# A list-scheduled hybrid decoder layer on eight cores: new SyncE durations and a transfer lane for the megabyte states in the build-time plan

## What was changed

Only numbers and nodes of the plan change. SyncE's steps get longer durations (0.1 us before for most, 0.35 to 3.0 us now). The megabyte transfers of the sample states, which were delays of 5 or 6 us after their issue, become steps of their own on a lane `'dma'` of the plan, which does one at a time, 5.0 us each; the loads of `w_out` (`wo`) and of the mixed rows (`mixg`) get 11.0 us each there. A later load waits in the plan for the issue of the one before it, no longer for its 5 us. What is computed, the buffers, the semaphores and the sizes of the transfers stay; the order of issues and instructions is what the scheduler makes of the new numbers.

```diff
@@ plan_dense
-        p.add(S, ('hst', n), 0.1, r, ...)
+        p.add(S, ('hst', n), 0.45, r, ...)
...
-        p.add(S, ('ft', u, j), 0.2, r, [(A, ('ft', u, j))])
+        p.add(S, ('ft', u, j), 1.0, r, [(A, ('ft', u, j))])
...
-    p.add(S, ('spill', u), 0.1 * len(w), period(u, 1) - 50, [(A, ('sils', u))])
+    p.add(S, ('spill', u), 0.75 * len(w), period(u, 1) - 50, [(A, ('sils', u))])
@@ plan_gdn: gbc 0.1 -> 0.55, nto 0.1 -> 0.4, ub 0.1 -> 0.6, rbl and pbl 0.1 -> 0.45, gst 0.1 -> 0.35, mix 0.1 -> 0.4
-        p.add(S, ('rpo', u, a), 0.2, r, w)
+        p.add(S, ('rpo', u, a), 1.25, r, w)
@@ plan_ssm: gbs 0.1 -> 0.6, hend 0.1 -> 0.4, ym 0.1 -> 0.7
@@ plan_start: norm 0.1 -> 0.35, grow 0.3 -> 1.8
@@ plan_sample_gdn
-    p.add(S, ('sin',), 0.6, r, DEND + [(S, ('spill', 7), 2.0)])
+    p.add(S, ('sin',), 3.0, r, DEND + [(S, ('spill', 7), 2.0)])
     for h in range(8):
-        w = [(S, ('stl', h - 1), 5.0)] if h else [(S, ('sin',))]
+        w = [(S, ('stl', h - 1))] if h else [(S, ('sin',))]
         if h >= 3:
-            w.append((S, ('sts', h - 3), 6.0))
-        p.add(S, ('stl', h), 0.1, r, w)
+            w.append(('dma', ('sts', h - 3), 1.0))
+        p.add(S, ('stl', h), 0.9, r, w)
+        p.add('dma', ('stl', h), 5.0, r, [(S, ('stl', h), 1.0)])
...
-    p.add(S, ('snto',), 0.1, r, [(V, ('snt', 0)), (V, ('snt', 1))])
+    p.add(S, ('snto',), 0.6, r, [(V, ('snt', 0)), (V, ('snt', 1))])
...
-            w = [...] if i else [(S, ('stl', h), 6.0), (V, ('sqk', g))] + (...)
+            w = [...] if i else [('dma', ('stl', h), 1.0), (V, ('sqk', g))] + (...)
...
-        p.add(S, ('sts', h), 0.1, r, [(V, ('su', h, 3))])
+        p.add(S, ('sts', h), 0.4, r, [(V, ('su', h, 3))])
+        p.add('dma', ('sts', h), 5.0, r, [(S, ('sts', h), 1.0)])
...
-            p.add(S, ('smix', g), 0.1, r, [(A, ('str', g))])
-
-    w = [(V, ('sf5', 1)), (S, ('sts', 7), 6.0), (S, ('sts', 6), 6.0), (S, ('sts', 5), 6.0)]
+            p.add(S, ('smix', g), 2.0, r, [(A, ('str', g))])
+
+    w = [(V, ('sf5', 1))] + [('dma', ('sts', h), 1.0) for h in (5, 6, 7)]
     for q in range(4):
         p.add(L, ('wo', q), 1.2, r + 50, w if q == 0 else [(L, ('wo', q - 1))])
+        p.add('dma', ('wo', q), 11.0, r + 50, [(L, ('wo', q), 1.0)])
-    p.add(S, ('mixg',), 0.2, ...)
+    p.add(S, ('mixg',), 0.6, ...)
+    p.add('dma', ('mixg',), 11.0, r + 50, [(S, ('mixg',), 1.0)])
@@ plan_sample_ssm: hnl, hns and their use by sht the same way
-        w = [(S, ('hnl', b - 1), 5.0)] if b else DEND
+        w = [(S, ('hnl', b - 1))] if b else DEND
...
-            w.append((S, ('hns', b - 3), 6.0))
-        p.add(S, ('hnl', b), 0.1, r, w)
+            w.append(('dma', ('hns', b - 3), 1.0))
+        p.add(S, ('hnl', b), 0.7, r, w)
+        p.add('dma', ('hnl', b), 5.0, r, [(S, ('hnl', b), 1.0)])
...
-        p.add(S, ('symo', g), 0.1, r + 1, [(V, ('sym', g))])
+        p.add(S, ('symo', g), 2.0, r + 1, [(V, ('sym', g))])
```

More of the change, by code:

```diff
@@ L273, in plan_dense @@
         r = period(u - 1, 1 if un[0] == 'g' and j == 2 else 0) + 61 + j
-        p.add(S, ('hst', n), 0.1, r, [(P, ('fs', *FMO[n - 2]))] if n >= 2 else [(S, ('norm', 12))])
+        p.add(S, ('hst', n), 0.45, r, [(P, ('fs', *FMO[n - 2]))] if n >= 2 else [(S, ('norm', 12))])
         w = [(P, ('fm', u, j, nc_ - 1, 3)), (S, ('hst', n), 3.0)]
@@ L353, in plan_gdn @@
                 w.append((S, ('grow', 1), 3.0))
-            p.add(S, ('gbc', u, tg), 0.1, r, w)
+            p.add(S, ('gbc', u, tg), 0.55, r, w)
             w = [(A, ('silu', u, 0, a))]
@@ L383, in plan_gdn @@
             p.add(V, ('nt', u, tg), 0.7, r + 1, w)
-            p.add(S, ('nto', u, tg), 0.1, r, [(V, ('nt', u, tg))] + ([(S, ('ub', u - 1, a), 4.0)] if u else []))
+            p.add(S, ('nto', u, tg), 0.4, r, [(V, ('nt', u, tg))] + ([(S, ('ub', u - 1, a), 4.0)] if u else []))
         prev = (u, 0) if a else (u - 1, 1)
@@ L388, in plan_gdn @@
             w.append((V, ('base16', *prev, 3)))
-        p.add(S, ('ub', u, a), 0.1, r, w)
+        p.add(S, ('ub', u, a), 0.6, r, w)
         w = [(S, ('ub', u, a), 3.5)]
@@ L408, in plan_gdn @@
                 w.append((P, ('lv', u, tg - 2, 64, 'P') if tg >= 2 else ('lv', u - 1, tg + 2, 64, 'P')))
-            p.add(S, ('rbl', u, tg), 0.1, r, w)
+            p.add(S, ('rbl', u, tg), 0.45, r, w)
             w = [(S, ('rpo', u, a), 4.0)]
@@ L414, in plan_gdn @@
                 w.append((V, ('norm', 16)))
-            p.add(S, ('pbl', u, tg), 0.1, r, w)
+            p.add(S, ('pbl', u, tg), 0.45, r, w)
             p.add(P, ('vt', u, tg), 0.45, r + 3, [(A, ('silu', u, 1, a)), (A, ('lnk', u, a))], 'R', (A, ('vt', u, tg)))
@@ L484, in plan_gdn @@
         if a:
-            p.add(S, ('gst', u), 0.1, r + 15, [(V, ('up', u, 15))])
+            p.add(S, ('gst', u), 0.35, r + 15, [(V, ('up', u, 15))])
             for tg in (2, 3):
@@ L505, in plan_gdn @@
                 p.add(A, ('tr', u, tg), 0.7, r + 15, [(P, ('tr', u, tg))])
-                p.add(S, ('mix', u, tg), 0.1, r + 15, [(A, ('tr', u, tg))])
+                p.add(S, ('mix', u, tg), 0.4, r + 15, [(A, ('tr', u, tg))])
     if last:
@@ L538, in plan_ssm @@
             w.append((V, ('me', v, 2 * (pp + 2) + 1)))
-        p.add(S, ('gbs', u, pp), 0.1, r, w)
+        p.add(S, ('gbs', u, pp), 0.6, r, w)
     for pp in range(8):
@@ L598, in plan_ssm @@
     p.add(A, ('hend', u), 0.4, r + 5, [(P, ('hend', u))])
-    p.add(S, ('hend', u), 0.1, r + 5, [(A, ('hend', u))])
+    p.add(S, ('hend', u), 0.4, r + 5, [(A, ('hend', u))])
     if un[2] == 1:
@@ L616, in plan_ssm @@
             p.add(V, ('ym', u, t), 0.7, r + 6, [(P, ('ym', u, t))])
-            p.add(S, ('ym', u, t), 0.1, r + 6, [(V, ('ym', u, t))])
+            p.add(S, ('ym', u, t), 0.7, r + 6, [(V, ('ym', u, t))])
 def plan_start(p):
@@ L645, in plan_start @@
         p.add(V, ('norm', t), 2.4, r, [(A, ('norm', t))])
-        p.add(S, ('norm', t), 0.1, r, [(V, ('norm', t))])
+        p.add(S, ('norm', t), 0.35, r, [(V, ('norm', t))])
         for kq in (0, 1):
@@ L684, in plan_start @@
         p.add(A, ('xwc', a), 0.4, r, [(V, ('sums',)) if a else (V, ('rest', 0))], table='exp')
-        p.add(S, ('grow', a), 0.3, r, [(A, ('rows', a))])
+        p.add(S, ('grow', a), 1.8, r, [(A, ('rows', a))])
 DEND = [(P, ('z', 13, k, 2, 0)) for k in (0, 1)] + [(P, ('fs', 13, j)) for j in (0, 1)]
@@ L712, in plan_sample_gdn @@
         p.add(V, ('snt', g), 0.7, r, [(P, ('sgram', g)), (A, ('sdt', g))])
-    p.add(S, ('snto',), 0.1, r, [(V, ('snt', 0)), (V, ('snt', 1))])
-    p.add(S, ('sub',), 0.1, r, [(S, ('snto',), 3.5), (P, ('y', 12, 15))])
+    p.add(S, ('snto',), 0.6, r, [(V, ('snt', 0)), (V, ('snt', 1))])
+    p.add(S, ('sub',), 0.6, r, [(S, ('snto',), 3.5), (P, ('y', 12, 15))])
     p.add(V, ('sbase4',), 1.9, r, [(S, ('sub',), 3.5)])
@@ L719, in plan_sample_gdn @@
         p.add(V, ('sbase16', i), 1.6 if i == 3 else 1.12, r, [(V, ('sbase16', i - 1) if i else ('sbase8', 1))])
-    p.add(S, ('spo',), 0.1, r, [(V, ('sbase16', 3))])
-    p.add(S, ('spb',), 0.1, r, [(S, ('spo',), 3.5)])
+    p.add(S, ('spo',), 0.6, r, [(V, ('sbase16', 3))])
+    p.add(S, ('spb',), 0.4, r, [(S, ('spo',), 3.5)])
     for g in (0, 1):
@@ L732, in plan_sample_gdn @@
         for i in range(4):
-            w = [(P, ('sks', h, i - 1))] if i else [(S, ('stl', h), 6.0), (V, ('sqk', g))] + ([(P, ('so', h - 2))] if h >= 2 else [])
+            w = [(P, ('sks', h, i - 1))] if i else [('dma', ('stl', h), 1.0), (V, ('sqk', g))] + ([(P, ('so', h - 2))] if h >= 2 else [])
             p.add(P, ('sks', h, i), 0.9, r, w, None if i else 'R', (A, ('kqt', h)))
@@ L767, in plan_sample_gdn @@
             p.add(A, ('str', g), 0.6, r, [(P, ('str', g))])
-            p.add(S, ('smix', g), 0.1, r, [(A, ('str', g))])
-    w = [(V, ('sf5', 1)), (S, ('sts', 7), 6.0), (S, ('sts', 6), 6.0), (S, ('sts', 5), 6.0)]
+            p.add(S, ('smix', g), 2.0, r, [(A, ('str', g))])
+    w = [(V, ('sf5', 1))] + [('dma', ('sts', h), 1.0) for h in (5, 6, 7)]
     for q in range(4):
         p.add(L, ('wo', q), 1.2, r + 50, w if q == 0 else [(L, ('wo', q - 1))])
-    p.add(S, ('mixg',), 0.2, r + 50, [(S, ('smix', 1), 2.5), (P, ('su', 7, 3)), (P, ('str', 1))])
+        p.add('dma', ('wo', q), 11.0, r + 50, [(L, ('wo', q), 1.0)])
+    p.add(S, ('mixg',), 0.6, r + 50, [(S, ('smix', 1), 2.5), (P, ('su', 7, 3)), (P, ('str', 1))])
+    p.add('dma', ('mixg',), 11.0, r + 50, [(S, ('mixg',), 1.0)])
 def plan_sample_ssm(p):
     r = period(13, 1) + 60
-    p.add(S, ('sbcl',), 0.1, r, DEND + [(S, ('spill', 13), 2.0)])
-    p.add(S, ('x2',), 0.2, r + 50, [(S, ('spill', 13), 3.0), (S, ('ft', 13, 0), 3.0), (S, ('ft', 13, 1), 3.0), (V, ('fs', 13, 1))])
+    p.add(S, ('sbcl',), 0.4, r, DEND + [(S, ('spill', 13), 2.0)])
+    p.add(S, ('x2',), 1.0, r + 50, [(S, ('spill', 13), 3.0), (S, ('ft', 13, 0), 3.0), (S, ('ft', 13, 1), 3.0), (V, ('fs', 13, 1))])
     send = [(V, ('ym', 13, 15)), (S, ('ym', 13, 15), 2.0), (S, ('hend', 13), 2.0)]
```

(11 more changed lines are left out.)

## The program it belongs to

```python
h = rmsnorm(x, p['attn_norm_w'])
proj = h @ p['w_in']
qkv_raw, z_g, b_raw, a_raw, z_s, xbc_raw, dt_raw = jnp.split(proj, offs, axis=-1)
qkv, gdn_conv_new = causal_conv(qkv_raw, gdn_conv, p['gdn_conv_w'], None)
...
o, gdn_S_new = gated_delta_chunked(q, k, v, g, beta, gdn_S)      # per head: solve a triangular system in each
...                                                              # chunk of 64, then a recurrence over the chunks
xbc, ssm_conv_new = causal_conv(xbc_raw, ssm_conv, p['ssm_conv_w'], p['ssm_conv_b'])
y, ssm_h_new = ssd_chunked(xs, dt, A, Bh, Ch, ssm_h)
...
x = x + jnp.concatenate([o, y], axis=-1) @ p['w_out']
h2 = rmsnorm(x, p['ffn_norm_w'])
x = x + (silu(h2 @ p['w_gate']) * (h2 @ p['w_up'])) @ p['w_down']
return x, (gdn_conv_new, gdn_S_new, ssm_conv_new, ssm_h_new)     # then a final rmsnorm
```

## The kernel as it stood

| | us |
|---|---|
| median of 3 runs | 2942.59 |
| lowest, highest | 2939.3, 3098.68 |
| the profiled execution | 2957.51 |
| its span, slowest core (core 6) | 2955.9 |
| PE busy in that span | 2623.7 (89%) |
| DVE busy | 1553.1 (53%) |
| DMA moved, mean | 85 GB/s |

### Its profile

One profiled execution on the slowest core, in us unless ns is written; L12 is line 12 of the kernel. 1 busy time (PEld: TensorE's weight loads), 2 busy tenths in 40 slices (PEclk: granted clock), 3 DMA queues, 4 the chain that ended last, 5 costly groups with the idle time before them and its releaser, 6 DMA issues.

```text
span 2955.9 us, 57654 instructions; the slowest of 8 cores (2916.3 to 2955.9 us)
## 1 busy us (share of the span) xinstructions
PE 2623.7 (89%) x18840; PEld 1756.0 (59%) x18963; DVE 1553.1 (53%) x3522; ACT 867.2 (29%) x2287; POOL 229.1 (8%) x210
## 2 busy tenths in 40 slices
PE   5789999998988989898479688799999999999995
PEld 4677777866867867677467434544544455444542
DVE  5677777667667668675465412343233422333226
ACT  5725555554554544433222103000000000000003
POOL 2000000000000000000021100001100111101100
PEclk8899999998998999898677899899999999999998
DMA  9625534344243456835456952557745676457723
GB/s 224 128 56 77 83 61 74 66 65 71 50 68 68 60 49 53 84 34 75 102 166 177 206 141 75 71 69 86 81 49 57 72 86 70 43 66 81 86 29 128
DMA packets 517420, 250.47 MB, mean 85 GB/s; under 512 B 364649, under 2 KB 488453, under 8 KB 513418
## 3 DMA queue, kind: packets, MB, share of 16 engines
q0 software_dynamic: 307152, 105.00, 33.8%
q1 hardware_dynamic: 209838, 140.73, 20.3%
q10 hardware_dynamic: 144, 1.05, 0.1%
HBM read 302.02 MB, written 49.71 MB: 119 GB/s over the span
## 4 chain that ended last, share of the span: by engine, by line
PE 75%; DMA 9%; DVE 8%; issue 4%; ACT 2%; SPq 1%; DVEq 0%; ACTq 0%
PE pb L1768 12%; PE pb L1340 12%; PE pb L1772 12%; PE pb L1780 11%; PE pb L1374 4%; PE pb L1745 4%; PE pb L1292 4%; DMA gbs<-GRd 2%; PE pb L1282 2%; PE pb L1276 2%; DVE tmb L2311 2%; DMA MIXd<-smt 1%; PE pb L1506 1%; PE pb L1499 1%; PE pb L1352 1%
## 5 line engine op out<-in xcount | busy, mean ns | idle before, releaser
L1340 PE MATMUL pb<-hT,w 128*128 128x348 bf16 (+1 forms) x2976 | 509.9, 319 | 22.7 <-DVE V L2314 10.4
L2311 DVE TENSOR_TENSOR fft<-sil,pb 128x512 bf16<-128x512 f32 x132 | 73.1, 554 | 609.3 <-PE pb L1772 609.3
L1340 PEld LDWEIGHTS pb<-hT,w 128*128 128x128 bf16 x2976 | 291.9, 100 | 165.2 <-issue 26.1
L1772 PE MATMUL pb<-h2t,wu 128*128 128x512 bf16 (+1 forms) x2068 | 362.4, 325 | 2.3
L1768 PE MATMUL pb<-h2t,wg 128*128 128x512 bf16 (+1 forms) x2078 | 361.1, 325 | 3.4 <-DVE h2t L2311 1.6
L1780 PE MATMUL pb<-wd,fft 128*128 128x512 bf16 x1551 | 341.9, 379 | 9.0 <-DVE fft L2311 7.2
L2290 ACT ACTIVATE sil<-pb 128x512 f32<-128x512 f32 x132 | 64.8, 491 | 935.3 <-PE pb L1768 935.3
L2311 DVE TENSOR_TENSOR x<-x,pb 128x512 f32<-128x512 f32 x396 | 271.6, 687 | 84.7 <-PE pb L1780 84.2
L1768 PEld LDWEIGHTS pb<-h2t,wg 128*128 128x128 bf16 x2112 | 179.3, 98 | 170.1 <-issue 1.6
L1772 PEld LDWEIGHTS pb<-h2t,wu 128*128 128x128 bf16 x2112 | 178.9, 98 | 166.1
L1780 PEld LDWEIGHTS pb<-wd,fft 128*128 128x128 bf16 x1584 | 154.2, 98 | 193.1 <-issue 8.8
(11 more groups left out here) (388 smaller groups left out, 3781.6 us busy)
## 6 DMA issues: line engine op xcount, KB each, us to landing
w<-w_in POOLq DMA_DIRECT2D x52, 512.0 KB, 9.6
wd<-w_down POOLq DMA_DIRECT2D x11, 2048.0 KB, 22.5
wg<-w_gate POOLq DMA_DIRECT2D x44, 512.0 KB, 7.6
wu<-w_up POOLq DMA_DIRECT2D x44, 512.0 KB, 10.6
xs<-xin SPq DMA_DIRECT2D x17, 1024.0 KB, 7.2
xs<-xin SPq DMA_DIRECT2D x36, 256.0 KB, 3.1
y<-wd SPq DMA_DIRECT2D x9, 1024.0 KB, 4.1
gbc<-GRd SPq DMA_DIRECT2D x32, 256.0 KB, 4.3
```

The costliest lines, as they stand in the source:

```text
L1340: ins = pe.matmul(b[:, 0:n + 4], W3[:, kc, :], hT3[:, kc, t0:t0 + n + 4], start=(kc == 0), stop=(kc == 15))
L1772: ins = pe.matmul(b[:, 0:n], wu[:, kc, :], H2T3[:, kc, t0:t0 + n], start=(kc == 0), stop=(kc == 15))
L2311: done(dve.tensor_tensor(out, a, b, op), *what)
```

## On the chip

| | before | changed |
|---|---|---|
| median of 20 runs each, us | 2947.81 | 2965.9 |
| the profiled execution, us | 2957.51 | 2967.55 |
| its span, slowest core, us | 2955.9 (core 6) | 2965.2 (core 1) |

The account below looks back on a forecast made before the run. The prediction took order ahead of the output projection, chiefly transfer waits in the sample states, as what could change; 1240 us behind 1718 us stay. 2942.6 - 17, tail and mixer units unchanged, gives about 2926 us, range 2888 to 2962.

Parts of the forecast that it names:

- The first hundred microseconds of the sample stage give back a third of their idle transfer time, 17 us: Sample-state stage: at 201 instead of 97 GB/s order could give back at most 52 us; a third, 17 us, was forecast.
- The small store that the solve hangs on: Store of 18.55 us before the samples' triangular solve; it would stand behind more megabytes, at worst doubling (18.6 us more).
- The tail keeps its length: End of the sample states: no change forecast, since the last stores and w_out still want the same engines.
- the store of 37.14 us: Among the last waits of the sample states: a store said to share the engines with the load of w_out.
- The plan places reloads where their buffers are free, so SyncE stands less before them: SyncE's list in the sample stage: less standing before a reload while others could go; no separate size given.
- The mixer units come out even: Mixer units: SyncE's longer steps reshuffle DVE and PE by fractions of a microsecond; waits move either way, net zero.
- The strongest way to the other side: Small store 18.6 us more, end tail 17.0 us, recurrence waits 25.9 us: about 3004 us; slower had chance 0.04.
- the recurrence's longest sum of waits: Recurrence in the mixer units: waits of 25.9 us that may move either way, net zero; at worst they double.
- That the DMA engines bound the tail in any order: Rival after the measurement: w_out, stores and last loads in flight fill the DMA engines (97% busy); no chance given.

## Afterwards

### Why the prediction was wrong

The prediction was 17 us faster; the kernel is 0.8% slower, about 20 us. The main cause: SyncE's new list issues the last megabyte of SSD states behind two more state stores and a small store of mixed rows, and these issues are long while the 8 MB of w_out are in flight (9.97, 16.32 and 15.01 us one after the other). The load goes out 19 to 22 us after its buffer is free, where it went out at once before. The other half of the delay is that the store that frees the buffer and the load itself are longer in flight beside w_out: 22 to 30 and 20 to 25 us, where it was 8 to 21 and 13 to 14. TensorE waits for that one load for 49 to 55 us on all eight cores, where it waited 7 to 19 us. With that load alone put back right behind the store that frees its buffer, the kernel took 0.9992 of the time before, and with w_out held until the load had landed, 0.9955, against the changed kernel's 1.0077 (1.0056 when it was run again on the same chip).

- *The first hundred microseconds of the sample stage give back a third of their idle transfer time, 17 us.* Right in direction, and more came: on the median of the cores the DeltaNet states end 25 us sooner (1593.0 against 1618.1 us), 4 us of which the changed kernel had when the mixer units ended. The small store that the solve hangs on landed in 3.2 to 8.1 us instead of 10.3 to 18.5, and the transfer that waits for it went out 3.35 us behind it. Before, SyncE issued a megabyte load 5 us ahead of it (1426.77 and 1431.96 us, core 6); in the changed kernel the last one went out 23 us ahead (1417.65 and 1440.98 us, core 1). That this is the reason was not tried alone.
- *The tail keeps its length.* This is the step that failed. From the last DeltaNet update to the last SSD update it grew from 58.1 to 86.5 us, which takes all of the 25 us. The prediction argued from bytes, which were the same. It didn't ask which issues the in-order list would place between a store and the load that reuses its buffer, nor where w_out would then start (75 us ahead of the last SSD update, before it was 48). A sign stood in the trace of before: the store of 37.14 us that the prediction read as a transfer sharing the engines with w_out was for 21.29 us of that still being issued on SyncE's queue.
- *The plan places reloads where their buffers are free, so SyncE stands less before them.* It does: its waits for the stores that free a buffer fell from 46.9 to 6.7 us on core 1. But the last load, the one that TensorE waits for, now stands behind other issues with its buffer free. The cause in the plan is the five entries of 11 us for w_out and the mixed rows on a lane that does one transfer at a time. With these five left off the lane the kernel took 0.9881 of the time before (0.9828 to 0.9934), and the last load was waited for by 2.8 to 8.3 us. So what was meant to describe the transfers more exactly made them worse: on the chip w_out is in flight beside the state transfers, in the lane it stops them.
- *The mixer units come out even.* Nearly so in the changed kernel, whose last w_in matmul comes 4 us sooner (1354.8 against 1359.1 us). But the new numbers have more in them than that. With SyncE's durations alone, and transfers as plain delays, the kernel took 0.9900 of the time before. With the five entries left out, the last w_in matmul comes at 1328.0 us, and the tail from the last DeltaNet update to the last SSD update takes 33.6 us instead of 86.5; TensorE's waits from 100 to 1340 us sum to 101 us (median of the cores), 128 with the five and 117 before. So the five entries reach back into the mixer units too, as the scheduler works over its lists in passes from the end and back. Which steps these are was not isolated.
- *The strongest way to the other side* was named as a longer tail, early loads that double the small store, and longer waits in the recurrence, 3004 us together. Of the three the tail came, and by more (28 us for 17); the small store went the other way, and the recurrence's longest sum of waits stood at 26.4 us against 25.9.

That the DMA engines bound the tail in any order is refuted for the changed kernel: they were 97% busy there from 1600 to 1700 us, and still a move of one load won 0.6 to 0.8%. It holds better for the kernel before, where holding w_out back moved the wait from the last load to the mixed rows (16.9 to 21.9 us) and left the time at 0.9998.

### What to carry to other kernels

In a list that an engine issues in order, look at what stands between the store that frees a buffer and the load that refills it: a busy share of 97% said nothing about that, one wait of 53 us pointed to it. A background transfer that has slack (w_out is used a quarter at a time by a projection that runs some 130 us, and held back in the changed kernel it was waited for by 0.8 us) is worth trying behind the last transfer that someone waits for: held back, it won 1.0% in the changed kernel and nothing in the kernel before. In a plan whose real engines serve such a transfer beside the others it should not take exclusive time. When a plan is made more exact, time each part of it alone: here the durations gave 1%, and five entries on the lane lost about 2%.

### What was not expected of the hardware

Issuing a transfer can itself hold the issuing queue for long. The store of 128 KB of `smt` took 15.01 us on SyncE's queue in the changed kernel while w_out was in flight, and 0.49 us with w_out held back. The Trainium skill, page "Perfetto Trace Analysis", section "DMA Instruction — HWDGE (DVE, Sync)", says that such a span ends when the descriptors have been made and the sequencer has pushed its semaphore updates, and that the movement of the data is not in it. The trace agrees: the last load's issue took 2.96 us, its landing 20.59 us. What held the issues is not in the traces. That the issues of 15 us and more go with w_out in flight is shown, but w_out is not the whole condition: in the plan without the five entries the same store took 4.2 to 13.7 us beside w_out, and the last load's issue took 7.4 to 10.3 us before w_out had started.
